# A two-layer hybrid transformer on one core: the experts' combination placed in the experts' block, rows turned by diagonals, and the Hyena stage reordered

## What was changed

- `combine_phase` becomes `combination`, five lists of instructions that are appended to those of the experts' block. GpSimd's gathers wait for a new semaphore, `s_all`, which ScalarE raises when all rows are stored.
- In the input stage and in the first combination the rows are not scaled in `xn` first. VectorE writes a diagonal matrix of inverse roots (`make_diagonal`), TensorE multiplies h by it, which turns and scales (`turn_scaled`), and the gain is applied as a per-partition factor when the product is copied out. In the input stage VectorE makes both copies, in the combination each of ScalarE and VectorE one. The final combination keeps the old form.
- `keep_busy` adds matmuls whose results nobody reads: in the routing, ahead of the first turn of expert rows, and ahead of each turn in the combination.
- A `primer` activation stands ahead of the first square root and of the first exponential.
- The attention head: TensorE and ScalarE no longer wait for two memsets at the start, but for the first one where it is read.
- The Hyena stage: order 0's signal spectra 0 and 1 come ahead of the filter spectra, the squares' sums and the layer norm come later, and the Conformer product and its additions to h go between the inverse parts of order 1, in four PSUM banks for two. Filter spectra of order 0 use the banks of order 1's. Some buffers have new homes.

```diff
@@ -210,6 +211,42 @@
         def load_column_gain(sp, gain):
             sp.dma_start(gcol[:, :], gain[0:1, :].rearrange("o (q c) -> (o q) c", c=KC)).then_inc(s_router, 16)
+        def load_column_factors(sp, gain):
+            sp.dma_start(gcol[:, :], gain[0:1, :].rearrange("o (q c) -> (o q) c", c=KC)).then_inc(s_gain, 16)
+        def make_diagonal(dve, t):
+            r = rows_of(t)
+            dve.wait_ge(s_root, t + 1)
+            dve_chain.link(dve, dve.reciprocal(inv_root[0:r, t:t + 1], root[0:r, t:t + 1]))
+            dve.tensor_scalar(xn[0:r, t, D - P:D - P + r], ident[0:r, 0:r], inv_root[0:r, t:t + 1], None, ALU.mult).then_inc(s_xn, 1)
+        def turn_scaled(pe, t):
+            r, bank = rows_of(t), 2 * t % 8
+            pe.wait_ge(s_xn, t + 1)
+            hc = h[0:r, t, :].rearrange("p (q c) -> p c q", c=KC)
+            for half in range(2):
+                for c in range(4):
+                    last = pe.matmul(ps[:, bank + half, c * P:c * P + r], hc[:, 4 * half + c, :], xn[0:r, t, D - P:D - P + r],
+                                     start=True, stop=True)
+                last.then_inc(s_turned, 1)
+        def scale_half(dve, yT, t, half):
+            r = rows_of(t)
+            if t == 0:
+                dve.wait_ge(s_gain, 16)
+            dve.wait_ge(s_turned, 2 * t + 1 + half)
+            dve.tensor_tensor(yT[:, 4 * half:4 * half + 4, time_cols(t)], turned(2 * t % 8 + half, t),
+                              gcol[:, 4 * half:4 * half + 4].unsqueeze(2).to_broadcast([P, 4, r]), ALU.mult).then_inc((s_low, s_high)[half], 1)
+        def scale_low(act, yT, t):
+            src = turned(2 * t % 8, t)
+            if t == 0:
+                act.wait_ge(s_gain, 16)
+            act.wait_ge(s_turned, 2 * t + 1)
+            for c in range(4):
+                last = act.mul(yT[:, c, time_cols(t)], src[:, c, :], gcol[:, c:c + 1])
+            last.then_inc(s_low, 1)
         def scale_router(dve, L, wr):
             dve.wait_ge(s_router, 16 * (len(router_loads) + 2 * (L + 1)))
...
+        def keep_busy(pe, count, bank):
+            for _ in range(count):
+                pe.matmul(ps[:, bank, :], ident[:, :], ident[:, :].unsqueeze(1).to_broadcast([P, 4, P]), start=True, stop=True)
         def clear_norm():
...
             with nc.Block() as block:
                 @block.sync
                 def _(sp):
...
@@ -267,12 +307,10 @@
                 @block.scalar
                 def _(act):
                     act.wait_ge(s_one, 2)
-                    for t in range(NT + 1):
-                        if t < NT:
-                            act.wait_ge(s_in[t], 16)
-                            square_and_root(act, t, t, xn)
-                        if t:
-                            copy_low(act, t - 1, t - 1, low, 2 * (t - 1) % 8)
+                    act.activation(primer[:, 0:1], eps[0:1, :], ACT.Sqrt)
+                    for t in range(NT):
+                        act.wait_ge(s_in[t], 16)
+                        square_and_root(act, t, t, xn)
                 @block.vector
...
+                            if t == 0:
+                                dve.wait_ge(s_ident, 16)
+                            make_diagonal(dve, t)
                         if t:
-                            copy_high(dve, t - 1, t - 1, high, 2 * (t - 1) % 8)
+                            scale_half(dve, yT, t - 1, 0)
+                            scale_half(dve, yT, t - 1, 1)
                 @block.tensor
                 def _(pe):
...
+                def combination_parts(s_all):
+                    inner.close()
+                    scope.close()
+                    return combination(s_all)
+                return expert_phase(L, moe_sems, al, ring, tiles, xgT, xg, s_x, tail, combination_parts)
         def gather(pool, p, xg, s_x):
...
+                keep_busy(pe, 5, SPARE_BANK)
...
                 last.then_inc(s_nt, 1)
+                keep_busy(pe, 1, SPARE_BANK)
...
+                s_all, = sems("all_rows_stored")
+                combine_sync, combine_gpsimd, combine_vector, combine_scalar, combine_tensor = combination_parts(s_all)
...
+                        combine_gpsimd(pool)
...
+                        combine_sync(sp)
...
+                        keep_busy(pe, 3, SPARE_BANK)
...
+                        combine_tensor(pe)
...
+                        act.sem_inc(s_all, 1)
+                        combine_scalar(act)
...
+        def combination(L, tiles, gain, xn, yg, gbc, s_all, yT=None, also=(), store=None):
+            s_add, = moe_sems("rows_added")
+            s_g = moe_sems(*(f"gather{n}" for n in range(2 * tiles)))
+            def sync(sp):
+                if yT is None:
+                    sp.wait_ge(s_all, 1)
+                    load_gain(sp, gbc, gain)
+                else:
+                    load_column_factors(sp, gain)
+                if also:
+                    sp.wait_ge(s_g[2 * tiles - 3], 16 * (L + 1))
+                for dst, src, done in also:
+                    sp.dma_start(dst, src).then_inc(done, 16)
+                if store is not None:
+                    s_out = sem("output_stored")
+                    for t in range(tiles):
+                        sp.wait_ge(s_xn, t + 1)
+                        sp.dma_start(store[0, P * t:P * t + P, :], xn[:, t, :]).then_inc(s_out, 16)
+                    sp.wait_ge(s_out, 16 * tiles)
+            def gpsimd(pool):
+                pool.wait_ge(s_all, 1)
+                for n in range(2 * tiles):
+                    t, k = divmod(n, 2)
+                    r = rows_of(t)
+                    pool.indirect_dma_start(yg[0:r, n, :], None, ys[:, :],
+                                            bass.IndirectOffsetOnAxis(posi[0:r, k, t:t + 1], 0)).then_inc(s_g[n], 16)
+            def add_rows(dve, t):
+                r = rows_of(t)
+                for k in range(2):
+                    n = 2 * t + k
+                    dve.wait_ge(s_g[n], 16 * (L + 1))
+                    dve.scalar_tensor_tensor(out=h[0:r, t, :], in0=yg[0:r, n, :], scalar=gate[0:r, k, t:t + 1],
+                                             in1=h[0:r, t, :], op0=ALU.mult, op1=ALU.add).then_inc(s_add, 1)
+                    dve.wait_ge(s_add, n + 1)
+            def vector_out(dve):
+                for t in range(tiles + 1):
+                    if t < tiles:
+                        add_rows(dve, t)
+                    if t >= 1:
+                        scale_rows(dve, t - 1, t - 1, gbc, xn)
+                dve.wait_ge(s_xn, tiles)
+            def vector(dve):
+                for t in range(tiles + 2):
+                    if t < tiles:
+                        add_rows(dve, t)
+                    if 1 <= t <= tiles:
+                        make_diagonal(dve, t - 1)
+                    if t >= 2:
+                        scale_half(dve, yT, t - 2, 1)
+            def scalar(act):
+                for t in range(tiles + 2):
+                    if t < tiles:
+                        act.wait_ge(s_add, 2 * t + 2)
+                        square_and_root(act, t, t, xn)
+                    if yT is not None and t >= 2:
+                        scale_low(act, yT, t - 2)
+            def tensor(pe):
+                if yT is not None:
+                    for t in range(tiles):
+                        if t == 4:
+                            pe.wait_ge(s_low, 1)
+                            pe.wait_ge(s_high, 1)
+                        keep_busy(pe, 2 if t else 8, 2 * t % 8)
+                        turn_scaled(pe, t)
+            return sync, gpsimd, vector if yT is not None else vector_out, scalar, tensor
         with ExitStack() as last:
...
                             else:
...
-                        pe.wait_ge(s_zb, 2)
                         for n in range(LAST):
                             if n < ITEMS:
...
+                                act.wait_ge(s_zb, 1)
...
-                        act.wait_ge(s_zb, 2)
+                        act.activation(primer[:, 1:2], eps[0:1, :], ACT.Exp)
...
+        def combination_0(s_all):
+            c1_tiles.extend((on_right(c1, "yT_c", [P, KC, T]), on_right(c1, "c1_w", [P, R, KC, P])))
+            yg = scope_alloc(mixing)("m0_yg", [P, 2 * NT, D])
+            return combination(0, NT, A["norm_mix1"], xn, yg, None, s_all, c1_tiles[0],
+                               [(c1_tiles[1][:, j, :, :], A["wc"][j], s_w[j]) for j in range(R)])
...
-        combine_phase(0, NT, A["norm_mix1"], xn, yT, [(wr[:, j, :, :], A["wc"][j], s_w[j]) for j in range(R)])
+            used = moe_phase(0, ring, held, NT, LOGIT_BANK, combination_0)
+        mixing.close()
...
-            homes = dft[:, :, :, :].rearrange("p a b n -> p (a b n)"), cc[:, :, :].rearrange("p c n -> p (c n)")
+            homes = dft[:, :, :, :].rearrange("p a b n -> p (a b n)"), w3[:, :, :].rearrange("p c n -> p (c n)")
...
-                wo_cc = product[:, 0:2 * HYC, :].rearrange("p (k a) n -> p k (a n)", k=HYC)
```

(137 more changed lines are left out.)

146 lines of the change are left out of this document (32 added, 114 removed).

## The program it belongs to

```python
for layer in range(DEPTH):
    y = rmsnorm(h, norm_mix[layer])
    if layer % 2 == 0: y = latent_neighbourhood_mixer(y, ...)
    else:              y = hyena_conformer_mixer(y, ...)
    h = h + y
    h = h + hierarchical_moe(rmsnorm(h, norm_ffn[layer]), ...)
return rmsnorm(h, norm_final)[:, N_META:]

# hyena_conformer_mixer, the two branches
for o in range(HY_ORDER):
    z = gates[o] * fft_long_conv(z, k_freq[:, o], hy_bias[o])
c = depthwise_conv(a * sigmoid(g), dw_w, dw_b)
c = silu(layernorm(c, ln_g, ln_b))
return concatenate([z, c]) @ w_out
```

## The kernel as it stood

| | |
|---|---|
| measured, median of 3 | 1427.81 us |
| the profiled execution, its own time / its span | 1426.67 / 1424.5 us |
| busy: TensorE, VectorE, ScalarE, GpSimd | 1189.3, 561.7, 270.6, 215.5 us |
| DMA, mean over the span | 210 GB/s |

### One profiled run, no edit

The page is one execution under the profiler, slowest core; times in us unless marked ns, Lnnn a source line. Parts: engine busy times, 40 slices in busy tenths (PEclk is TensorE's granted clock), DMA queues, the critical chain, the costliest instruction groups (busy, mean ns, idle before and its releaser), DMA issues. The chain is left out here.

```text
span 1424.5 us, 16251 instructions
## 1 busy us (share of the span) xinstructions
PE 1189.3 (83%) x6394; PEld 764.5 (54%) x6394; DVE 561.7 (39%) x1062; ACT 270.6 (19%) x510; POOL 215.5 (15%) x264
## 2 busy tenths in 40 slices
PE   6999899779879997782899987979889699988870
PEld 5784566445555654441688863335355565545430
DVE  2301376642232221114468977059063422211114
ACT  3000454521111111002221223101202111100101
POOL 1110011200042221113000002022010322211102
PEclk9999899989969999996799998999999699999995
DMA  8300029627179999985322310000019699999955
GB/s 263 114 15 1 10 68 314 232 97 308 47 272 416 417 419 417 418 339 204 109 74 75 115 64 0 0 0 1 1 59 388 254 410 417 417 418 417 409 209 200
DMA packets 73593, 299.48 MB, mean 210 GB/s; under 512 B 30013, under 2 KB 30525, under 8 KB 47208
## 3 DMA queue, kind: packets, MB, share of 16 engines
q1 hardware_dynamic: 58728, 272.36, 49.3%
q0 software_dynamic: 14464, 25.49, 5.0%
q10 hardware_dynamic: 320, 0.52, 0.2%
HBM read 291.27 MB, written 48.96 MB: 239 GB/s over the span
## 5 line engine op out<-in xcount | busy, mean ns | idle before, releaser
L724 PE MATMUL ps<-m_w,m_xgT 128*64 128x256 f32 x1056 | 254.3, 396 | 42.6 <-DMA m_w<-in_moe_w 38.8
L725 PE MATMUL ps<-m_w,m_xgT 128*64 128x256 f32 x1056 | 255.0, 398 | 0.0
L724 PEld LDWEIGHTS ps<-m_w,m_xgT 128*64 128x64 f32 x1056 | 148.5, 143 | 141.0 <-issue 83.2
L725 PEld LDWEIGHTS ps<-m_w,m_xgT 128*64 128x64 f32 x1056 | 148.9, 144 | 0.0
L1817 PE MATMUL ps<-yT_c,c_w 128*128 128x264 f32 x640 | 148.0, 396 | 0.6 <-PEq L970 0.6
L742 PE MATMUL ps<-m_w,m_hT 128*64 128x512 f32 x264 | 126.3, 601 | 16.9 <-issue 15.5
L1817 PEld LDWEIGHTS ps<-yT_c,c_w 128*128 128x128 f32 x640 | 124.8, 196 | 23.8 <-issue 1.8
L743 PE MATMUL ps<-m_w,m_hT 128*64 128x512 f32 x264 | 127.4, 605 | 0.0
L806 POOL DMA_INDIRECT ys_rows<-rows,m_y_rows x64 | 63.6, 993 | 353.8 <-DVE rows L772 353.8
L768 DVE COPY m_hT<-ps 128x128 f32<-128x128 f32 x66 | 19.2, 291 | 240.5 <-PE ps L734 240.5
L755 ACT ACTIVATE m_sg<-ps 64x256 f32<-64x256 f32 x66 | 24.8, 375 | 385.0 <-PE ps L725 385.0
(11 more groups left out here) (343 smaller groups left out, 1675.2 us busy)
## 6 DMA issues: line engine op xcount, KB each, us to landing
m_w<-in_moe_w SPq DMA_DIRECT2D x198, 1024.0 KB, 25.8
ys_rows<-in_zeros SPq DMA_DIRECT2D x24, 512.0 KB, 23.7
c_w<-in_wc SPq DMA_DIRECT2D x20, 512.0 KB, 3.5
a_w<-in_wa SPq DMA_DIRECT2D x13, 512.0 KB, 5.2
xs_rows<-in_zeros SPq DMA_DIRECT2D x8, 512.0 KB, 8.3
qkT<-in_a_w_out SPq DMA_DIRECT2D x8, 512.0 KB, 24.6
xt_rows<-rows SPq DMA_DIRECT2D x8, 512.0 KB, 4.4
h<-in_x SPq DMA_DIRECT2D x4, 512.0 KB, 6.2
```

The source lines that it names most:

```text
L724: pe.matmul(ps[C, bank, 0:HID], x[:, c, :], w1[r][:, c, :], start=c == 0, stop=c == KC - 1)
L725: last = pe.matmul(ps[UP, bank, 0:HID], x[:, c, :], w3[r][:, c, :], start=c == 0, stop=c == KC - 1)
```

## Measured

Run time stayed within half a per cent, down by 0.4%.

The changed kernel takes 1422.87 us (median of 10 runs, 1418.21 to 1427.23), the kernel before 1429.21 us beside it: a ratio of 0.996, 95% interval 0.9943 to 0.9978. So it is faster, by 6 us, where 34.5 us were forecast. The profiled execution has a span of 1420.6 us, 3.9 us less than the one before.

A forecast was written before the change was run, and what follows sets the result against it. Most of the span was taken as bound by TensorE (1189 us busy) or, in the experts' stages, weight loads; gains at the joints sum to minus 34.5 us, 1427.8 to about 1393 us, range 1380 to 1407.

The forecast's parts named there:

- Input stage: Before the first projection (20.80 us): primed table, 0.2 us diagonal for 1.28 us scaling, ScalarE's copies gone; about 15.5 us, minus 5.
- Combination between the layers: First gather to projection: VectorE carries 4.7 us for each row tile, the diagonal takes off 1.1; minus 4.5 us.
- the way to a slower kernel: Reordered Hyena chain stalls on VectorE over 35 us, low-clock filler stands ahead of turned rows: about 1434 us; slower, chance 0.02.
- Attention head: First scores no longer wait 4.01 us for an unread memset, and the exponential's table load goes; minus 4 us.
- all stages follow one another, so the gains add up: Whole kernel: the stages' gains sum to minus 34.5 us.
- Ends of the experts' stages: Experts to combination: 6.46 us of idleness before the first gather; 2.5 us gained for each layer, minus 5.
- Clock: Matmuls keeping TensorE busy return perhaps 2 us at the projection and about 2 in each of two routings; minus 6.
- Hyena stage: Moved conformer products fill TensorE's 9.71 and 3.95 us waits; the 7.8 us wait for the last product stays; minus 10.
- the two waits from shared banks: Hyena stage: shared filter banks add two waits of about 2.6 and 1.4 us.
- VectorE has room there: Hyena stage: VectorE has room for the reordered work, within the minus 10 us term.

## Review

### Why the prediction was wrong, point by point

The kernel went from 1429.21 to 1422.87 us, 6 us, where a gain of 34.5 us, to 1393 us, had been forecast. **The main cause: turning the rows by a product with a diagonal made TensorE the bound of two stages that VectorE and ScalarE had bound.** A turn by transposes is 8 matmul instructions for a tile of rows, about 1.1 us at full clock; the fp32 product is 16 instructions of 0.24 us, 3.84 us. The forecast had counted the product's cost on VectorE (a diagonal of 0.29 us for a scaling of 1.28 us) and nothing on TensorE. With transposes put back, and all else of the change kept, the kernel took 1407.04 us. With the product kept but reading 128 neighbouring columns of h in place of every eighth, it took 1405.50 us. So this step cost 13 to 19 us of the 28 us between forecast and result, by whether ratios, medians or profiled spans are compared.

1. *Input stage: 5 us less were forecast; it took 5.6 us more.* The primed table did its part, the first diagonal was ready at 6.3 us. Then 80 matmuls ran for 19.42 us without a gap, and the projection started at 26.4 us, not 15.5. With transposes it started at 17.3, with neighbouring columns at 18.0. The step that failed is the exchange of "row scaling plus transposes" for "diagonal plus product" at the price of the diagonal alone. The rest, 15.5 to 17.3 us, is a second price left out: ScalarE's copies did not vanish but went to VectorE. With the transposes back, VectorE was busy for 8.41 of the 8.6 us before 17 us, well over half of it with copies.

2. *Combination between the layers: 4.5 us less were forecast; it took 8.7 us more.* The same step, and a second: the filler matmuls (four instructions, 1.88 us, ahead of each tile's turn but the first) had been booked as filling idle time. TensorE had idled between turns before (2.06 and 2.66 us); with turns of 3.84 us there was no idle time, and they stood in the queue ahead of work that was ready. Without them the stage took 32.1 us in place of 38.4, with the product still slow. There was no clock for them to win at these turns either: with the step of eight columns, 16 products took 3.9 us at a granted clock of 0.50 and 3.84 us at 1.00. The forecast did name the filler ahead of the turns, but as the way to a slower kernel and at low clock, and gave it no share of the likely case.

3. *Attention head: 4 us less were forecast; the whole attention took 2.9 us more.* The gain was real where it was looked for: the first scores waited 1.07 us in place of 4.01, and the exponential's table was loaded. It was given back 50 us later. GpSimd copies two heads' meta columns only behind its wait for 88 small table loads; these began with the block at 171.0 us and ended at 216.14 us however early in the block the scores began; in all seven kernels with the change, whose blocks began between 160.9 and 171.1 us, they ended 44.3 to 45.1 us behind the block's first memset on GpSimd. TensorE, now ahead, waited 6.5 us for the copy, and its granted clock was 0.89 between 220 and 240 us where it had been 1.00. With the two copies moved ahead of that wait the out stage started at 320.0 us in place of 326.3, and the kernel took 1417.31 us. Two more kernels with the unmoved copies started it at 323.8 and 324.1 us, so some 2 of the 2.9 us are the difference of one execution from another, and the wait took back 4 to 6 us. The step that failed: "all stages follow one another, so the gains add up". A head start inside a stage adds up only if nothing in the stage is tied to a fixed time.

4. *Ends of the experts' stages: 2.5 us for each layer were forecast.* 4.8 us came in layer 0 (last copy of an expert's rows to first gather, 8.9 to 4.2 us), 0.4 in layer 1 (from the last stores' issue to the gather 5.8 and 5.4 us). The sum was right by luck, as its halves were not.

5. *Clock: 6 us less were forecast, with three places for it.* Layer 0's experts took 3.8 us less with expert 0 at full clock, and layer 1 up to its last expert 2.8; in the seven kernels with the change that last stretch took 0.4 to 5.7 us less than before. The second projection and the convolution took 2.7 us less in this execution only: in six further kernels with the change they took 157.0 to 158.6 us, where the kernel before took 156.9, so this part of the term is not shown. In layer 0's routing the gain was handed back. From the issue of the gather of rows to the first turn it took 6.0 us in place of 4.3. The filler is part of it: six instructions stand right ahead of that turn, from 412.28 to 416.7 us, and then TensorE waited 1.09 us for the rows. In six further kernels with the change it took 4.3 to 5.5 us, at granted clocks of 0.50 to 0.62, and the turn followed it without a wait for the rows. No kernel was run without it.

6. *Hyena stage: 10 us less were forecast; it took 7.4 us less.* The waits of 9.71 us for the layer norm and of 3.95 us at 1049 us vanished, the 7.5 us for the last product stayed, and the two waits from shared banks came at 2.54 and 1.39 us, all as told. The step "VectorE has room there" failed in one place: the third filter's products wait 3.58 us for VectorE's folding, since they no longer have Conformer work ahead of them, and run at a low clock behind it (granted 0.58; 6.60 us for 8 matmuls, where 16 take 7.11 at full clock). With the stage alone in its old order the kernel took 1435.07 us, slower than the kernel before: without this part the change would have been a loss.

With the three faults repaired together (neighbouring columns, no filler in the combination, the meta copies first) the kernel took 1396.96 us. That this is close to the forecast of 1393 us is in part luck, since its stages do not match the forecast's terms: in its trace the input stage is 1.9 us shorter than before (5 forecast), the combination 2.2 (4.5), the Hyena stage 6.1 (10), but the attention 6.3 (4) and layer 0 from its out stage to the first gather 6.7 (4.5). The terms that failed failed by leaving out a price on another engine or a tie to a fixed time.

The Trainium skill, "SBUF — State Buffer", in the passage on 16-byte cachelines under "Door 1: The DMA port swizzle", says that steps up to four fp32 elements are free and that an access which goes to a new line each time pays. The step of eight in the fp32 product's stationary operand agrees with it (334 ns for a weight load, 226 with neighbouring columns); the transposes here do not show the price (206 ns at the same step). The Trainium skill, "TensorE: Matmul & The Clock Gate", in "Part 4: PE-mode transpose", says that a transpose is a matmul in a mode of its own with the identity as other operand. The trace agrees: its rows name `ident` and `rows` as the two operands. In these traces a transpose is one instruction where an fp32 product is two.

### What to carry to other kernels

- Before a scaling is folded into a matmul, price the matmul on TensorE as what it becomes: for fp32 here, a transpose of 128 by 128, one instruction of 0.13 to 0.15 us, turned into two of 0.24 us. Look first for a layout in which the stationary operand is read in neighbouring columns. Here only weights and gains had to be laid out to match, outside the kernel, and it took 1405.50 us.
- Work that is taken off one engine lands on another. Price the copies on the engine that gets them: here VectorE, with all copies of the input stage, became the bound as soon as the turns were cheap.
- Filler matmuls belong where TensorE waits in every iteration by the new schedule, not by the old one; ahead of work that is ready they are plain delay. Check too that the work behind them runs faster at the higher clock at all.
- When a wait is taken from the head of a stage, look through the stage for waits on loads that start with it. A small copy behind such a wait on a side engine can return the whole gain.

### What the runs showed of the hardware that was not expected

- The price of a step of eight fp32 columns in the stationary operand depends on what the matmul is. Sixteen fp32 products took 3.84 us with the step and 1.95 without; eight transposes with the same step took 1.05 to 1.16 us.
- With the step, fp32 products took the same time at either clock: 16 of them 3.9 us at a granted clock of 0.50 and 3.84 us at 1.00. With neighbouring columns they took 3.78 and 1.95 us.
- An fp32 product on a tile of 16 rows took as long as on one of 128 (3.98 and 3.84 us for 16 matmuls). The moving operand had 16 columns in place of 128, the weight load 128 columns in both; that the weight load sets the time is the likely reason, and was not tested by itself.
- 88 small loads on one queue took 0.42 to 0.47 us each to issue for most of them and were all in 44.3 to 45.1 us behind the start of their block, in seven kernels.
- In the faster routing the time from the gather's issue to the first turn rose from 4.3 to 6.0 us. Both gathers were issued while weight loads still ran (365 and 418 GB/s in the 3 us around the issue); the filler ahead of the turn explains part of it, and whether the earlier issue (13.1 us behind the first weight load in place of 14.7) explains the rest was not tested.
